# Prompt attention with the values as stationary operand, heads on column halves

**Trace summary.** One profiled execution on the slowest core, in us unless ns is written; L12 is line 12 of the kernel. 1 busy time (PEld: TensorE's weight loads), 2 busy tenths in 40 slices (PEclk: granted clock), 3 DMA queues, 4 the chain that ended last, 5 costly groups with the idle time before them and its releaser, 6 DMA issues. The chain is left out here.

```text
span 2280.0 us, 35893 instructions
## 1 busy us (share of the span) xinstructions
PE 2014.5 (88%) x13417; PEld 1870.7 (82%) x13417; DVE 987.8 (43%) x2164; ACT 661.7 (29%) x1419; POOL 49.7 (2%) x89
## 2 busy tenths in 40 slices
PE   3987989886699999998765999999999998999895
PEld 3976868665588888887644999999999998999885
DVE  6223743215355555555554453332233322335645
ACT  4211511210334434443442333320122101213442
POOL 2000000000000000000000000000000000000000
PEclk9988999897799999999987999999999999999998
DMA  3110012224211112201335111111111111101112
GB/s 116 37 37 1 0 65 65 90 96 114 96 44 38 38 47 76 69 25 51 104 108 201 37 46 46 46 46 44 39 49 43 46 46 37 52 28 51 53 34 86
DMA packets 117380, 133.91 MB, mean 59 GB/s; under 512 B 16313, under 2 KB 97234, under 8 KB 116186
## 3 DMA queue, kind: packets, MB, share of 16 engines
q1 hardware_dynamic: 107866, 124.69, 17.4%
q10 hardware_dynamic: 9408, 7.88, 1.0%
HBM read 121.18 MB, written 15.53 MB: 60 GB/s over the span
## 5 line engine op out<-in xcount | busy, mean ns | idle before, releaser
L314 PE MATMUL banks<-normed_high,dense_high 128*128 128x344 f32 x1248 | 402.2, 322 | 18.5 <-DVE ple_result L2313 11.2
L315 PE MATMUL banks<-normed_low,dense_high 128*128 128x344 f32 x1248 | 399.8, 320 | 0.0
L316 PE MATMUL banks<-normed_high,dense_low 128*128 128x344 f32 x1248 | 399.7, 320 | 0.0
L314 PEld LDWEIGHTS banks<-normed_high,dense_high 128*128 128x128 f32 x1248 | 235.7, 189 | 21.5 <-DVE ple_result L2313 13.2
L314 PE MATMUL banks<-xn_high,dense_high 128*128 128x344 f32 x720 | 234.5, 326 | 16.6 <-DVEq L300 16.6
L296 ACT ACTIVATE dense_high<-dense_raw 128x1024 fp32r<-128x1024 f32 (+2 forms) x91 | 89.2, 981 | 540.5 <-PE banks L316 500.2
L315 PEld LDWEIGHTS banks<-normed_low,dense_high 128*128 128x128 f32 x1248 | 235.4, 189 | 0.3 <-issue 0.2
L316 PEld LDWEIGHTS banks<-normed_high,dense_low 128*128 128x128 f32 x1248 | 235.5, 189 | 0.0
L315 PE MATMUL banks<-xn_low,dense_high 128*128 128x344 f32 x720 | 233.4, 324 | 0.0
L316 PE MATMUL banks<-xn_high,dense_low 128*128 128x344 f32 x720 | 233.2, 324 | 0.0
L1269 PE MATMUL banks<-cache_high,compress_w_high 128*128 128x256 f32 x512 | 152.1, 297 | 12.5 <-DVE cache_low L1501 12.5
(11 more groups left out here) (362 smaller groups left out, 3652.3 us busy)
## 6 DMA issues: line engine op xcount, KB each, us to landing
dense_raw<-in_w_gate_up SPq DMA_DIRECT2D x44, 512.0 KB, 3.7
kv_a<-in_cache_cmp SPq DMA_DIRECT2D x256, 64.0 KB, 1.8
key_slot<-in_slc_k SPq DMA_DIRECT2D x128, 64.0 KB, 1.8
dense_raw<-in_w_down SPq DMA_DIRECT2D x16, 512.0 KB, 3.5
value_slot<-in_slc_v SPq DMA_DIRECT2D x80, 64.0 KB, 1.8
x_chunk<-in_x SPq DMA_DIRECT2D x8, 516.0 KB, 3.7
h<-in_x SPq DMA_DIRECT2D x1, 4128.0 KB, 13.5
out_y<-result SPq DMA_DIRECT2D x8, 516.0 KB, 3.0
```

What stands on the lines that cost most here:

```text
L314: self.nc.tensor.matmul(out, self.high[:, s, k], high[:, k, cols(g)], start=k == 0, stop=False)
L315: self.nc.tensor.matmul(out, self.high[:, s, k], low[:, k, cols(g)], start=False, stop=False)
L316: last = self.nc.tensor.matmul(out, self.low[:, s, k], high[:, k, cols(g)], start=False, stop=k == n - 1)
```

**Old kernel.**

| Stretch (us from the start) | what runs | PE busy | DVE busy | ACT busy | granted TensorE clock |
|---|---|---|---|---|---|
| 790 to 890 | attention beside compression | 94.72 of 100 | 51.51 | 40.51 | 1.00 |
| 990 to 1060 | the same, near its end | 68.06 of 70 | 36.41 | 27.41 | 1.00 |
| 1060 to 1174 | the last attention units | 87.27 of 114 | 60.16 | 48.12 | 0.94 |
| 1174 to 1215 | decode scores | 17.16 of 41 | 21.80 | 13.57 | 0.69 |
| 1215 to 1262 | decode values, mix, start of the projection | 33.47 of 47 | 20.25 | 12.80 | 0.80 |

**Task.**

```python
def one_block(b):                       # window branch; the selected branch has the same form
    ...
    s = jnp.einsum('bqkgd,bnkd->bkgqn', qc, kv[:, :, 0]) * SCALE
    p = masked_softmax(s, mask)
    return jnp.einsum('bkgqn,bnkd->bqkgd', p, kv[:, :, 1])
...
o_nsa = (gate_a[:, :, 0] * o_cmp + gate_a[:, :, 1] * o_slc + gate_a[:, :, 2] * o_win)
o_nsa = o_nsa.reshape(B, T, NSA_WIDTH).astype(h.dtype)
...
mix = jnp.concatenate([rms_norm(o_nsa, norm_nsa_out), o_hg], axis=-1)
h = h + mix @ w_out
```

**Change tried.** The values become the stationary operand, one head's 64 columns at a time, and the turned probabilities the moving one, so the output lies with features on partitions (head 0 on the lower half, head 1 on the upper) and queries along the free axis. Since the coefficient now varies along the free axis, it is spread over the partitions by products with the identity ("spread"), copied by ScalarE, and used by VectorE as a full operand. The products of both heads of a unit stand together behind the next unit but one's compression; the spread stands behind the second turn. In the mix block the transposes go; squares are summed by matmuls and the factors are spread the same way. The order of cache and window loads changes, and semaphores are cleared by GpSimd inside a later block instead of by SyncE with a barrier of all engines (three places before).

```diff
-def clear_semaphores(nc):
-    for semaphore in USED:
-        nc.sync.sem_clear(semaphore)
-    USED.clear()
-    nc.all_engine_barrier()
+def clear_beside(block, finished):
+    @block.gpsimd
+    def _(pool):
+        for semaphore in finished:
+            pool.sem_clear(semaphore)
...
-VALUES_EARLY = 5
+VALUES_EARLY = 6
...
             for b in range(VALUES_EARLY):
+                if b == 5:
+                    sp.wait_ge(blocks_kept, STEPS)
                 load_slot(sp, m, m.dram["slc_v"], b, m.value_slots[b], m.values_in)
...
-            def product(u, k):
-                n = 2 * u + k
-                g, i, kind, first, tiles = units[u]
-                pe.wait_ge(kept_act, n + 1)
-                pe.wait_ge(kept_dve, second_banks(n + 1))
+            def spread(u):
+                pe.wait_ge(coefficient_ready, u + 1)
                 if u == FREE_AT:
                     pe.wait_ge(blocks_kept, STEPS)
                 if u >= FREE_AT:
                     pe.wait_ge(weighed, u - 1)
                 elif u >= 1:
                     pe.wait_ge(weighed, u)
                 o = value_bank(u)
-                at = k * (4 * HEAD - HEAD)
+                for c in range(1 + is_near(u)):
+                    for k in range(KVH):
+                        last = nc.tensor.matmul(o[k * HEAD:(k + 1) * HEAD, (2 + c) * P:(3 + c) * P],
+                                                coefficient[:, u % 2, k, c:c + 1].to_broadcast([P, HEAD]),
+                                                m.identity[:], start=True, stop=True, skip_group_check=True)
+                last.then_inc(coefficient_turned, 1)
+            def product(u):
+                g, i, kind, first, tiles = units[u]
+                o = value_bank(u)
+                pe.wait_ge(coefficient_kept, u + 1)
+                pe.wait_ge(kept_act, 2 * u + 2)
+                pe.wait_ge(kept_dve, second_banks(2 * u + 2))
                 v, column = (m.kv_b, 128) if is_near(u) else (m.kv_a, 384)
                 for t in range(tiles):
-                    last = nc.tensor.matmul(o[:, at:at + P], probs_t[:, k, t], v[:, first + t, column:column + P],
-                                            start=t == 0, stop=t == tiles - 1)
+                    for k in range(KVH):
+                        last = nc.tensor.matmul(o[k * HEAD:(k + 1) * HEAD, 0:P],
+                                                v[:, first + t, column + k * HEAD:column + (k + 1) * HEAD],
+                                                probs_t[:, k, t], start=t == 0, stop=t == tiles - 1, skip_group_check=True)
...
             for u in range(U + 1):
                 compress(u)
+                if u >= 2:
+                    product(u - 2)
                 if u >= 1:
                     turn(u - 1, 0)
-                if u >= 2:
-                    product(u - 2, 1)
                 if u < U:
                     scores(u)
                 if u >= 1:
                     turn(u - 1, 1)
-                    product(u - 1, 0)
-            product(U - 1, 1)
+                    spread(u - 1)
+            product(U - 1)
...
(ScalarE)
                 if u < U:
                     exponentials(u, 1)
+                if u >= 1:
+                    keep_coefficients(u - 1)
...
(VectorE)
                 if u < U:
                     maximum(u, 0)
                     maximum(u, 1)
+                if u >= 1:
+                    coefficients(u - 1)
...
(decode scores)
-LATE = (6, 5, 7)
+LATE = (6, 7)
...
-            for b in range(DEC):
+            for b in (4, 5, 6, 7, 0, 1, 2, 3):
+                if b == 0:
+                    sp.wait_ge(scores_done, 1)
...
-            for i in range(QT):
-                ...
-                nc.scalar.activation(m.bank[7].rearrange("p (g f) -> p g f", g=GQA), m.q_a[:, :, i * P:(i + 1) * P],
-                                     ACT.Square, accum_out=m.row_sums[:, i:i + 1]).then_inc(squared, 1)
...
(mix)
-                for c in range(4):
-                    last = nc.tensor.transpose(m.bank[i % OUT_BANKS][:, c * P:(c + 1) * P],
-                                               m.q_a[:, c, i * P:(i + 1) * P], m.identity[:])
+                    for g in range(GQA):
+                        last = nc.tensor.matmul(m.bank[0][:, i:i + 1], m.prompt_squares[:, g, i * P:(i + 1) * P],
+                                                m.mean_weights[:, 0:1], start=g == 0, stop=g == GQA - 1)
...
+                    last = nc.tensor.matmul(m.bank[1 + i // 4][:, (i % 4) * P:(i % 4 + 1) * P],
+                                            m.row_sums[:, i:i + 1].to_broadcast([P, P]), m.identity[:],
+                                            start=True, stop=True)
```

More of the change, by code:

```diff
@@ L91, in phase, with finished_semaphores @@
     return sem
-def clear_semaphores(nc):
-    for semaphore in USED:
-        nc.sync.sem_clear(semaphore)
+def finished_semaphores():
+    finished = list(USED)
     USED.clear()
-    nc.all_engine_barrier()
+    return finished
+def clear_beside(block, finished):
[3 more added lines that the diff above has]
+            pool.sem_clear(semaphore)
 def cols(group):
@@ L1022, in compress_prompt @@
         block = stack.enter_context(nc.Block())
+        clear_beside(block, m.finished)
         UNITS = 4
@@ L1156, in attend_and_compress @@
         probs_t = sb("probs_turned", [P, KVH, QT, P])
-        weighted = sb("weighted", [P, 4, KVH, 2, HEAD])
+        weighted, spread_out = sb("weighted", [P, 4, 2, P]), sb("coefficients_spread", [P, 2, 2, P])
         top, bias, total = sb("score_max", [P, 2, 2, KVH]), sb("exp_bias", [P, 2, 2, KVH]), sb("exp_total", [P, 4, KVH, 2])
@@ L1171, in attend_and_compress @@
         inverse_ready = sem("inverse_total_ready")
-        coefficient_ready = sem("coefficient_ready")
+        coefficient_ready, coefficient_turned = sem("coefficient_ready"), sem("coefficients_spread_done")
+        coefficient_kept = sem("coefficients_spread_kept")
         weighed = sem("branch_weighed")
@@ L1363, in product @@
                 o = value_bank(u)
-                at = k * (4 * HEAD - HEAD)
+                for c in range(1 + is_near(u)):
[10 more added lines that the diff above has]
+                pe.wait_ge(kept_dve, second_banks(2 * u + 2))
                 v, column = (m.kv_b, 128) if is_near(u) else (m.kv_a, 384)
                 for t in range(tiles):
-                    last = nc.tensor.matmul(o[:, at:at + P], probs_t[:, k, t], v[:, first + t, column:column + P],
-                                            start=t == 0, stop=t == tiles - 1)
+                    for k in range(KVH):
+                        last = nc.tensor.matmul(o[k * HEAD:(k + 1) * HEAD, 0:P],
+                                                v[:, first + t, column + k * HEAD:column + (k + 1) * HEAD],
+                                                probs_t[:, k, t], start=t == 0, stop=t == tiles - 1, skip_group_check=True)
                 if is_near(u):
-                    at += P
-                    last = nc.tensor.matmul(o[:, at:at + P], probs_t[0:BLOCKS, k, tiles],
-                                            m.vc_prompt[0:BLOCKS, 0:P], start=True, stop=True)
+                    for k in range(KVH):
+                        last = nc.tensor.matmul(o[k * HEAD:(k + 1) * HEAD, P:2 * P],
+                                                m.vc_prompt[0:BLOCKS, k * HEAD:(k + 1) * HEAD],
+                                                probs_t[0:BLOCKS, k, tiles], start=True, stop=True, skip_group_check=True)
                 last.then_inc(product_done, 1)
@@ L1446, in keep, with keep_coefficients @@
                 if u >= 1:
-                    act.wait_ge(product_done, 2 * u + k - 1)
+                    act.wait_ge(product_done, u)
                 keep_turned(copy, u, k, 0).then_inc(kept_act, 1)
+            def keep_coefficients(u):
+                c = 1 + is_near(u)
+                act.wait_ge(coefficient_turned, u + 1)
+                copy(spread_out[:, u % 2, 0:c], value_bank(u)[:, 2 * P:(2 + c) * P].rearrange(
+                    "p (c q) -> p c q", c=c)).then_inc(coefficient_kept, 1)
             for i in range(QUADS):
@@ L1467, in _ @@
                     exponentials(u, 1)
+                if u >= 1:
+                    keep_coefficients(u - 1)
+                if u < U:
                     keep(u, 0)
@@ L1481, in gather @@
                 g, i = units[u][:2]
-                out = m.q_a[:, g, i * P:(i + 1) * P].rearrange("p (k d) -> p k d", k=KVH)
+                out = m.q_a[:, g, i * P:(i + 1) * P]
                 slc, near = weighted[:, (u - 1) % 4], weighted[:, u % 4]
                 pool.wait_ge(weighed, u + 1)
-                nc.gpsimd.tensor_tensor(out, slc[:, :, 0], near[:, :, 0], ALU.add).then_inc(added, 1)
+                nc.gpsimd.tensor_tensor(out, slc[:, 0], near[:, 0], ALU.add).then_inc(added, 1)
                 pool.wait_ge(added, u)
```

(141 more changed lines are left out.)

**Predicted.** TensorE, in order and busy about 95 of 100 us, was taken to bound attention beside compression. Lost 59 us there and 5 behind it, less 11 and 13 of later gains: +40 us, 2,322 us, range 2,285 to 2,360.

**After the run.** Run time went up by 10.1%.

The kernel after takes 2511.76 us (median, 2509.81 to 2516.3) where the kernel before takes 2281.82 us: the ratio is 1.1013, 95% interval [1.0992, 1.1034], so it is slower by 230 us. The profiled execution's span is 2514.5 us with 36,680 instructions; that of before was 2280.0 us.

A forecast was written before the change was run, and what follows sets the result against it.

The forecast's parts named there:

- the wait: TensorE at the spread, behind the second turn, stands for VectorE's coefficients: 2.4 us a unit in 49 units beside compression.
- the lower clock: TensorE beside compression was taken as busy about 95 of 100 us at full clock; the sum has no clock term.
- The place of the loss: Attention beside compression: the spread waits for coefficients VectorE computes behind both heads' maxima; about 59 us lost net.
- The gain of the products: Value products in each of 64 units: two heads side by side on column halves, 2.1 us halved, 1.0 us a unit.
- The spread: Spreading products on TensorE, added in each unit: 0.2 us a unit.
- The last units: The 15 attention units behind compression, already bound by the softmax chain: perhaps 5 us lost.
- The later gains: Behind attention: 11 us from value slot 5 leaving SyncE's issue chain, 13 us from clearing beside other work.
- the mix stage: The rebuilt mix stage, counted among the later gains: held even, no gain or loss.

**Why the prediction was right in its direction and wrong in its size.**

The main cause of the measured 230 us is that TensorE, whose queue is in order, waits at the spread (the small products that lay each query's coefficient over the partitions) for coefficients that VectorE computes behind the next unit's maxima: 207.9 us in 63 waits, and a lower clock on top. With the coefficients computed earlier by VectorE, and their spread copied earlier by ScalarE, and all else kept, the kernel took 2299.3 us instead of 2511.8. With a like wait alone put into the kernel before, that one took 2480.9 us in one run instead of 2279.9.

Two steps of the forecast's sum failed above all: the wait was put too short, and the lower clock that follows from it was put at nothing. The two profiled executions differ by 234.5 us where 40 were forecast. Of the missing 194 us, the compression matmuls at the lower clock are 73.5, the standing 52, the last attention units 32, the spread 20, other attention matmuls 10, and the smaller later gains 6.

- **The place of the loss was right.** The prediction named this wait and its reason, and a slower kernel. It forecast 2,322 us, at most 2,360, and measured was 2511.8.
- **The wait was sized too small.** It was put at 2.4 us a unit, from one unit of the kernel before in which VectorE starts on the maxima as the scores end, at 1048.24 us:

```profile
1048.29 0.30 DVE L1531 TENSOR_TENSOR banks<-banks,causal_add_sb 128x128 f32<-128x128 f32 x1 [0.65 <-PE banks L1326]
```

That unit was not typical: over the units beside compression the same delay was 0.8 us on average, hidden before the change. In the kernel after, the maxima start 1.3 us after the end of the scores, since VectorE still sums, splits and weighs, and the second bias starts 2.5 us later. So the wait measured 3.6 us a unit there (171.3 us of standing ahead of 47 spreads). Net of the waits that went, standing grew by 151 us, where 99 us were forecast (49 times 2.4, less 19).
- **The clock was left out.** The sum kept full clock throughout, and gave no reason. The kernel before had 1.00 from 790 to 890 us, the kernel after 0.81, and the compression matmuls, not touched by the change, took 267.8 us instead of 194.3. That this follows from standing is shown by filling part of the wait: 12 useless products a unit, put ahead of the spread, brought the clock to 0.98 and these matmuls to 198.4 us, and the kernel got faster by 58 us. The Trainium skill, "TensorE: Matmul & The Clock Gate", Part 1, says that the clock gate goes by how busy the engine has been recently; these runs agree, 0.81 at 75 us of 100 busy against 0.98 at 91. The busy share alone does not fix the clock: from 1080 to 1180 us the kernel before was also busy for 75 of 100 us, at 0.93.
- **The gain of the products was right.** Halving was forecast as 1.0 us a unit, 49 us; the products beside compression went from 105.9 to 56.9 us. (The 1,103 product instructions that it counted are those up to 1150 us; the whole trace has 1,184, which makes 2.2 us a unit and not 2.1.) The Trainium skill, "TensorEngine Tiling (Array Packing)", Tiling Modes, says that different tiles can load and multiply in parallel; the halved time agrees.
- **The spread was sized too small.** Forecast were 0.2 us a unit, 10 us; measured 30.4 us beside compression, and 22.7 us with 12 useless products in each wait. Scores, turning and the compression's block products grew by 9.6 us together, which the prediction didn't have. The Trainium skill, "TensorEngine Tiling (Array Packing)", Tiling Modes, says that changing the tiling mode drains the engine; a share of this may be that, but no run here takes it apart.
- **The last units were sized too small.** The attention units behind the compression were to lose 5 us, and lost 37.4. The prediction said only that the softmax chain already bounds them. Standing grew by 21.5 us, the spread added 10.7, turning and scores grew by 16.1, and the products shrank by 10.9.
- **The later gains were sized too large.** 24 us were forecast, 18.3 measured (6.3 ahead of the attention, 12.0 behind it). The wait ahead of the decode values fell from 11.9 to 3.2 us and that ahead of the output projection from 8.5 to 3.3 us, much as forecast, and the part from the projection to the end gave back 9.9 us; but the mix stage, which normalizes the attention's rows for the projection, was held even and grew by 13 us. From the first decode value product to the end of the last matmul ahead of the projection it took 24.1 us before and 37.3 after. In it the sums of squares for 8 query tiles are now 64 matmul instructions in a row over 13.8 us, some 0.21 us apart, at a granted clock of 0.50 (1456 to 1470 us); ScalarE's squares hold up only the first weight load, by 0.42 us. How much of the 13 us is the clock's was not taken apart. Both timelines follow, before and after:

```profile
1215.66 0.61 PE L1897 MATMUL banks<-kv_a,new_probs_turned 8*8 8x128 f32 x8 [11.95 <-PEq L1628]
...
1238.67 1.06 PE L1936 MATMUL banks<-decode_squares,mean_weights_sb 128*128 128x8 f32 x8 [0.29 <-ACT decode_squares L1965]
1248.24 0.65 PE L314 MATMUL banks<-xn_high,dense_high 128*128 128x344 f32 x1 [8.51 <-DVEq L300]
```

```profile
1451.98 0.61 PE L1935 MATMUL banks<-kv_a,new_probs_turned 8*8 8x128 f32 x8 [3.16 <-PEq L1666]
...
1456.05 13.81 PE L1917 MATMUL banks<-mean_weights_sb,prompt_squares 128*128 128x1 f32 x64
...
1487.41 1.87 PE L1969 MATMUL banks<-decode_squares,mean_weights_sb 128*128 128x8 f32 x8 [0.29 <-ACT decode_squares L2002]
1492.60 0.65 PE L321 MATMUL banks<-xn_high,dense_high 128*128 128x344 f32 x1 [3.31 <-DVEq L307]
```

Even with both coefficient steps moved (2299.3 us), the kernel is 0.9% slower than before. By the trace the layout then saves 49 us of products beside compression and pays 22.9 us for the spread, 9.5 us in scores, turning and block products, 11.8 us in the compression matmuls and 26.5 us more standing, most of it at a bank that spread and weighing share; the last units cost 16.2 us more and the rest of the kernel gives back 21 us. Whether a second bank would turn this into a gain was not tried.

**What to carry to other kernels.**

Where an in-order engine gets a new small step, read not only what the step costs but where its input stands in the queue of the engine that makes it; one block moved in VectorE's program and one in ScalarE's were worth 212 us here. When a change makes a nearly full TensorE stand for some microseconds in each round, price the clock too: the untouched matmuls beside the wait cost 73.5 us here, about half of what the added standing cost.

**What the runs showed of the hardware.**

Regular waits of about 3.6 us, with TensorE still busy for 75 of 100 us, went with a granted clock of 0.81; useless products in the same place brought it to 0.98 and shortened the kernel by 58 us, though they took 142 us themselves. A float32 product of this kernel appears as two matmul instructions, so 24 products of 128 columns at full clock took 5.5 us and not 2.6. Two products on column halves took the time of one: 32 instructions in 1.97 us, where 16 on the full width had taken 1.95 us.
